# Modulation units of an attention group: in two halves between its steps, or in one piece behind its values

## The diff under test

In the attention's loop the four units of a group now follow its values in one piece: TensorE no longer does two units ahead of turning the weights and two ahead of the values. The step that turns the sums of the group before, and waits for their copy, moves with them. On VectorE the step with `mod_store` of the group before and `mod_copy` of this one moves behind the group's `out_rest`. The last group's turn and store come after the loop.

```diff
@@ vector engine, the attention's loop @@
                     weights(G)
                     if G + 1 < NG:
                         tops(G + 1)
-                    mod_step(UPC)
                     if b != "B":
                         first, step = (g, 2) if b == "A" else (8 + 2 * g, 1)
                         out_rest(first, step, t, banks[4][:, 0:2 * P].rearrange("p (k n) -> p k n", n=P))
...
                         out_rest(4, 1, t, banks[4][:, :].rearrange("p (k n) -> p k n", n=P), scale=sub_g[:, l:l + 1])
-                    mod_step(0)
-
+                    mod_step(UPC)
+
+
+                mod_step(0)
@@ tensor engine, the attention's loop @@
                 for G, (j, b, t, g) in enumerate(GROUPS):
                     if G + 1 < NG:
                         scores(G + 1)
-                    mod_step(2)
                     turn_weights(G)
-                    mod_units(UPC - 2)
                     values(G)
-                    mod_step(0)
+                    mod_step(UPC)
                     if g == 0 and j + 1 < len(jobs()):
                         turn_qk(j + 1)
+                mod_step(0)
                 pe.wait_ge(out_low, at.done("out"))
```

## The computation

```python
def modulation(cond, w_mod, b_mod):
    m = jax.nn.silu(cond) @ w_mod + b_mod          # w_mod: 2048 x 12288 for each layer
    return jnp.split(m[:, None, :], 6, axis=-1)

def layer(x, cond, lp, lam_init, cache, rope):
    sh1, sc1, g1, sh2, sc2, g2 = modulation(cond, lp['w_mod'], lp['b_mod'])
    h = rmsnorm(x, lp['norm1_g']) * (1 + sc1) + sh1
    a_q, a_k, a_v, b_q, b_k, b_v, c_q, c_k, c_v, f = project_in(h, lp['w_in'])
    ...  # o_a, o_b, o_c: softmax(q k^T) v with a sink (A), a difference of two softmaxes (B), a bias (C)
    o_b = rmsnorm(o_b, lp['diff_sub_g']) * (1.0 - lam_init)
    o_f = fourier_mix(f)
    x = x + g1 * merge_branches(h, (o_a, o_b, o_c, o_f), lp['w_branch'], lp['w_gate'], lp['b_gate'], lp['w_out'])
    h2 = rmsnorm(x, lp['norm2_g']) * (1 + sc2) + sh2
    return x + g2 * hier_moe(h2, ...), ctx
```

## Where the time went without the edit

| | |
|---|---|
| median of 3 runs | 2861.21 us (2860.1 to 2870.5) |
| the profiled execution | 2851.74 us, span 2850.0 us |
| granted TensorE clock, mean | 0.938 |
| busy share: PE, DVE, ACT | 91%, 54%, 45% |
| attention of the first layer | scores from 343.5 us, last turn of sums until 490.6 us |
| DMA in 345 to 380 us, 380 to 420, 420 to 460, 460 to 500 | 354, 339, 280, 320 GB/s |

### Profiler output for the unedited kernel

How to read it: one execution, slowest core, us unless ns; L and a number is a source line. 1 busy time by engine, 2 the same in 40 slices (tenths; PEclk the granted TensorE clock), 3 DMA queues, 4 the chain that set the end, 5 groups by cost and what they waited for, 6 DMA issues and landing times. The chain is left out here.

```text
span 2850.0 us, 33803 instructions
## 1 busy us (share of the span) xinstructions
PE 2594.6 (91%) x12386; PEld 1948.7 (68%) x12387; DVE 1548.3 (54%) x1975; ACT 1281.6 (45%) x1720; POOL 71.9 (3%) x68
## 2 busy tenths in 40 slices
PE   6699778999999898999987997789999998899997
PEld 1488534888888484688766883458888876678875
DVE  0444333454545353599885443335454545479987
ACT  0244233443434231588763432334444434268875
POOL 0000000000000000121000000000000000011100
PEclk7699898999999897999997998899999998999998
DMA  9655787555555758599874559765555543659975
GB/s 391 255 192 177 306 352 287 187 182 188 191 187 183 281 195 312 208 354 354 314 283 139 195 178 363 310 251 193 178 200 182 192 164 133 224 183 352 363 294 213
DMA packets 115641, 690.00 MB, mean 242 GB/s; under 512 B 24749, under 2 KB 30669, under 8 KB 32945
## 3 DMA queue, kind: packets, MB, share of 16 engines
q1 hardware_dynamic: 115504, 688.08, 64.9%
HBM read 683.58 MB, written 4.46 MB: 241 GB/s over the span
## 5 line engine op out<-in xcount | busy, mean ns | idle before, releaser
L915 DVE TENSOR_TENSOR low_w<-raw_w,high_w 128x1024 fp32r<-128x1024 f32 x904 | 1076.8, 1212 | 734.8 <-ACT high_w L555 726.7
L555 ACT ACTIVATE high_w<-raw_w 128x1024 fp32r<-128x1024 f32 x904 | 941.2, 1053 | 772.1 <-PE bank L1470 670.3
L1468 PE MATMUL bank<-high_w,in_high 128*128 128x512 f32 (+1 forms) x1856 | 724.5, 390 | 20.4 <-DVE low_w L915 20.4
L1469 PE MATMUL bank<-low_w,in_high 128*128 128x512 f32 (+1 forms) x1856 | 720.6, 388 | 0.0
L1470 PE MATMUL bank<-high_w,in_low 128*128 128x512 f32 (+1 forms) x1856 | 720.5, 388 | 0.0
L1468 PEld LDWEIGHTS bank<-high_w,in_high 128*128 128x128 f32 x1856 | 351.7, 189 | 104.0 <-issue 33.9
L1470 PEld LDWEIGHTS bank<-high_w,in_low 128*128 128x128 f32 x1856 | 351.4, 189 | 71.6
L1469 PEld LDWEIGHTS bank<-low_w,in_high 128*128 128x128 f32 x1856 | 351.7, 190 | 70.0
L1488 PE MATMUL bank<-mod_w,cond 128*32 128x512 f32 x1536 | 247.6, 751 | 82.4 <-DMA mod_w<-in_w_mod 74.9
L1828 PE MATMUL bank<-high_w,win_high 128*128 128x512 f32 x512 | 207.8, 406 | 5.3 <-DVE win_low L1334 5.3
L1830 PE MATMUL bank<-high_w,win_low 128*128 128x512 f32 x512 | 199.9, 390 | 0.7 <-issue 0.7
(11 more groups left out here) (221 smaller groups left out, 2159.3 us busy)
## 6 DMA issues: line engine op xcount, KB each, us to landing
mod_w<-in_w_mod SPq DMA_DIRECT2D x192, 1024.0 KB, 8.0
raw_w<-in_w_gate SPq DMA_DIRECT2D x128, 1024.0 KB, 4.8
raw_w<-in_w_exp_gate_up SPq DMA_DIRECT2D x128, 1024.0 KB, 5.0
raw_w<-in_w_in SPq DMA_DIRECT2D x64, 1024.0 KB, 4.8
raw_w<-in_w_exp_down SPq DMA_DIRECT2D x64, 1024.0 KB, 5.3
raw_w<-in_w_branch SPq DMA_DIRECT2D x32, 1024.0 KB, 4.7
raw_w<-in_w_out SPq DMA_DIRECT2D x32, 1024.0 KB, 4.7
raw_w<-in_w_in_rest SPq DMA_DIRECT2D x8, 512.0 KB, 3.8
```

What stands on the lines that cost most here:

```text
L555: act.activation(high_w[:, part, ks, 0:width], raw_w[:, slot, ks, 0:width], ACT.Copy).then_inc(high_ready, 1)
L915: dve.tensor_tensor(low_w[:, part, ks, 0:width], raw_w[:, slot, ks, 0:width], high_w[:, part, ks, 0:width].bitcast(F32), ALU.subtract).the ...
L1468: pe.matmul(out, highs[:, kk, t, :], high_w[:, part, k, 0:width], start=start, stop=False)
L1469: pe.matmul(out, highs[:, kk, t, :], low_w[:, part, k, 0:width], start=False, stop=False)
```

## Forecast, written ahead of the run

The prediction took each attention group's serial chain, 13.4 us with the units against the transfers' 10.0, as the bound: 82 us over 24 groups less 31 us of waits, about 51 us longer, for 2912 us, range 2878 to 2945.

## On the chip

The kernel now needs 3.5% more time.

The changed kernel takes 2958.86 us (median, 2954.69 to 2962.33) against 2860.65 for the kernel before on the same chip: a ratio of 1.0347, 95% interval 1.0323 to 1.0372, so some 98 us slower.

What follows compares the result with a forecast made beforehand.

Steps and rivals of the forecast that it cites:

- the units join the chain: Attention groups: four units, formerly free in TensorE's waits, lengthen each serial chain from 9.2 to 13.4 us, past the transfers' 10.0.
- the length of the units and the turn: Attention, each group's chain: four units at 1.06 us each, 4.2 us, and the turn of the sums at 1.0 us.
- the pace before and the credit: Attention: transfers allow 10.0 us a group, so 24 x 3.4 = 82 us lost, less 31 us of vanishing weight waits.
- the chain that was read: One attention group: copying sums 0.69 us, store to copied weights 5.5, values 1.8, turn 1.0, store 0.2; together 9.2 us.
- The other side: Attention: transfers set the pace in both orders, earlier cache load saves some 8 us a layer; about 2846 us, faster 0.06.

## Afterwards

### Why the prediction was wrong in size, and right in direction

**The main cause.** Moving the four modulation units behind the values put them on the serial chain of every attention group, where before they ran while TensorE had to wait for maxima, exponentials and copied weights; and the wait that this left empty, up to 3.7 us a group, let TensorE's granted clock fall to one half, so that the turn of the sums and most of the units ran at half speed on that chain. The attention went from 147.1 to 199.8 us in the first layer and from 148.8 to 200.0 in the second. Filling that wait with idle products brought the change's loss from 3.47% (98 us) to 1.85%, at a clock of 0.92 instead of 0.74 in the first layer's attention. That is close to half of the loss, but 0.92 is also above the 0.88 of the kernel before. Against the kernel before, units and turns were busy for 16.6 us more in the first layer's attention and all of TensorE's work for 23.8 us more, of 52.7 us that the attention there lost. As an estimate from these rows, 31 to 45% of the loss is the clock, and the rest comes from the order itself.

**Right: the units join the chain.** The forecast said that the chain of copy, normalising, maxima, exponentials, values and turn would get the four units added and would outlast the transfers. It does: a B group's cycle is 16.6 us with VectorE and ScalarE idle through the units, and TensorE's products do not wait for modulation weights any more. With the units in one piece but ahead of the turned weights, and VectorE's copy where it was before, the kernel was only 0.84% slower than before, so the place counts and not the one piece. Eight idle products more ahead of each group's units, 46 us in all, made the kernel 38 us longer with the units behind the values (the clock kept up by filling the wait) and 18 us with the units in their old place.

**Wrong: the length of the units and the turn.** This is the step that failed. The forecast put the four units into a group's chain at 4.2 us and the turn at 1.0, from rows of a TensorE at or near full clock, and carried them into an order that takes away the work in TensorE's waits. Measured in the first layer's attention, units take 65.52 / 12 = 5.46 us a group and turns 20.10 / 12 = 1.68; in one B group the granted clock was 0.50 from the wait on until late in the units. That is 1.9 us a group more than was put in, some 46 us over the 24 groups, about as much as the forecast of 51 us falls short of the measured 98. Even in the kernel before the units had taken 55.62 / 12 = 4.64 us on average, at a clock of 0.88. With idle products in the wait they took 49.13 / 12 = 4.09 and 1.11 us: the durations of the forecast, and a total of 49 us lost by the medians (2903.87 less 2854.45, the kernel before as measured beside it) where it had said 51. Some of that agreement is luck, by the next point.

**Wrong: the pace before and the credit.** The forecast compared a group's chain with the units in it, 13.4 us, with the 10.0 us in which the transfers bring four units, and then took off 31 us, 1.3 a group, for TensorE's waits for weights, which would vanish. A pace set by the transfers already contains those waits, so they were counted twice. And the groups before took 147.1 / 12 = 12.3 us on average, not 10.0. From one copy of sums to the next, nine cycles of the first layer took 9.5 to 12.8 us and two took 18.5 and 19.1. Both long ones hold the normalised sums of a B group, which the chain that was read does not have; the first also has 4.2 us of TensorE's waits for modulation weights, the second the biased scores of a sample C group. The two errors nearly cancel, and that is the luck: with the wait filled, and so near the clock that the forecast took for granted, the mean cycle grew from 12.26 to 175.8 / 12 = 14.65 us, by 2.4 us, where 3.4 less 1.3 had been forecast. In the changed kernel it was 16.65 us, so the growth is 4.4 us in each of 24 groups, 105 us by the first layer's rows.

**The other side did not come.** The forecast's strongest rival was that the weights' stream sets the pace in both orders, and gains from an earlier load of the caches. In the first layer's attention the stream fell from 330 to 243 GB/s. The waits of TensorE's products for it fell from 15.3 us to none, those of its loads of operands from 26.0 us to 0.4, while SyncE's queue waited 161.5 us, before 113.4, until TensorE's units had freed a buffer. With the units late, it was the buffers that came free late; as forecast, the stream stood still at times (0 GB/s from 437.4 to 440.2 us, just ahead of a group's units).

**VectorE's order.** Part of the chain is that the copy of the sums stands ahead of the next group's normalising. With the copy behind that group's maxima, and TensorE as changed, the ratio was 1.0283 instead of 1.0347, about 18 us, so normalising ahead of the copy, while the units run, helps a little (the clock, 0.79 instead of 0.74 in the first layer's attention, may have part in it); the rest of the softmax must still wait for scores that TensorE makes after them.

The Trainium skill, "TensorE: Matmul & The Clock Gate", Part 1, "What's actually happening", has half rate as the default state, which activity releases. The trace agrees: 0.50 in the stretch after the wait, 0.99 in the stretch behind the units, and 0.92 over the first layer's attention once products filled the wait.

What stays open: how the 1.85% that is left with the filler divides between the units' own time, the place of VectorE's store and copy, and the later start of the weights' stream. With the units ahead of the turned weights the clock was 0.80 though TensorE's waits for copied weights were shorter (12.3 us in the layer against 32.2), and no run tells what of that 0.84% is clock. Nor was the kernel before run with idle products in its own waits, so the share of the clock in the loss stays an estimate.

### What to carry to other kernels

Independent work that sits in front of a wait has a second use beside its own: it covers the wait and, here, kept TensorE's clock up (0.88 against 0.74 in the first layer's attention). Before moving such work, follow the chain of one cycle with it in its new place, ask what is left in the gap it came from, and size everything that runs after that gap by rows at the lower clock. And a pace that transfers set already contains the waits for them: credit either the pace or the waits, not both.

### What the hardware showed that was not expected

Work without any use made the changed kernel faster: 112 idle products in TensorE's waits, 30.37 us of its time in the first layer's attention, shortened that stretch by 24.0 us. And the clock follows the gaps within one group: in the changed kernel the granted clock read 1.00 while TensorE sat idle for 2.74 us ahead of one group's values, 0.50 during the turn right behind them, and 0.99 again after the units of another.
